# Half units of the down projection at new places, bf16 transposes of the normalised rows, and GpSimd's scaling passes inside the mixer, in a fused hybrid layer on eight cores

## The chip, the cores and the metric

The kernel runs on the eight cores of one Trainium2 chip. Each core computes one stream of 4096 frames and one sample of 64 frames; the cores share nothing but the chip. A core has five engines with queues of their own: TensorE (PE in the profile, PEld its weight loads), VectorE (DVE), ScalarE (ACT), GpSimd (POOL) and SyncE (SP). They meet through semaphores only. The metric is the device time of the slowest core in microseconds; the kernel before takes 1674.08 us, the median of three runs.

## What is computed

One layer of a streaming encoder: two token mixers (a state-space recurrence and windowed attention) read one projection, a common output projection follows, then LayerNorm, SwiGLU and LayerNorm.

```python
proj = einsum('bld,de->ble', x, w_in)          # [z | x, B, C | dt | q | k | v]
xbc = silu(causal depthwise conv of width 4)   # xs, bm, cm
dt = softplus(dt_raw + dt_bias);  a = -exp(a_log);  cum = cumsum(dt * a)   # per block
decay = exp(cum_l - cum_s) for s <= l
y = (cm bm^T * decay) (xs dt) + cm s_prev * exp(cum) + d_skip * xs
s = exp(cum_end) * s_prev + bm^T (xs dt exp(cum_end - cum))
g = y * silu(z);  y = g * rsqrt(mean(g^2) + eps) * w        # gated norm, two groups
o = softmax over a window of 3 chunks, ALiBi bias, one sink per head
out = concat(y, o) @ w_out
h = layer_norm(alpha * x + out) * ln1_g + ln1_b
y = layer_norm(alpha * h + (silu(h @ w_gate) * (h @ w_up)) @ w_down) * ln2_g + ln2_b
```

## The kernel before

The 4096 frames go in eight tiles of 512, tiles 1 to 8, each of four blocks of 128 rows; tile 0 is the sample. The list `ORDER` names every step as (name, tile, index). Each engine's program walks this one list and issues its own part of each step, so the list sets the order in every queue. An engine that waits keeps all that is behind it in its queue waiting.

One period of the list holds the second half of tile t-1 and the first half of tile t:

- **Projections** of tile t: `z`, `q`, `k`, `v`, `dt`, `x` on TensorE (L808 to L865), evicted by ScalarE and VectorE. Among them stand the end of tile t-1's mixer (`oa 3`, the statistics `os`, the normalisation `ob` on ScalarE at L1234), the transposes `ht` of the normalised rows into `hT` (L995), and the second LayerNorm of tile t-2 (`la`, `lb`).
- **Feed-forward** of tile t-1: `gu`, 352 matmuls on `hT` (L1016) into banks of PSUM; ScalarE and VectorE make `act` (L1251, L1539). The convolution of tile t runs beside it on VectorE (`cv`, three taps per channel group, L1368).
- **Mixer** of tile t with the down projection of tile t-1. Per block b: `sc` scores (two, one per KV group), `L` a masked copy of dt * a (L1411 on VectorE, in tiles 0 and 1 L694 on GpSimd), `seg` segment sums from it, `fa` transposes of x and B, `pv` attention times values, `MT` decay times C B^T (L1442), `ya` the block's output (L943), `st` its state, `bb` the gate and the squares, `gn` the gated norm (L1485, two halves), `mt` transposes into `mix`, `oa` the output projection (L986), `os` the statistics of the first LayerNorm. The steps of a block lag by fixed numbers of slots. GpSimd makes the root of the gated norm in `bb` (L700, L703) and of the LayerNorm in `os` (L625 to L629).
- **Half units** `dn`: the down projection is cut into 32 half units of 11 matmuls (L1048, two make one accumulator of 128 rows by 256 columns). They stand between the mixer's steps, by the numbers in `before_stage`. Their accumulators alternate between banks 0 and 1: the first half of a unit waits until VectorE has added the unit before last into the rows (L1554). That pass stands in VectorE's queue where the second half of the unit stands in the list.

The mixer's other results take PSUM in pairs of banks. `two` hands out three pairs in turn, and the claim waits for the eviction of what was in the pair three claims earlier.

The first LayerNorm's gain and bias are applied twice. In the eviction of `ht` they are per partition (`G1C`, `B1C`); for the residual, GpSimd multiplies and adds them in the rows (`ha`, `affine`, L633 and L635), after the last `ht`. `lb` uses the same two lines for the second LayerNorm and then stores y.

Of the kernel before, what the change touches and what calls it, by code (L numbers as in the profile page):

```python
# [1680 lines left out]
```

## Time and profile before

| what | value |
|---|---|
| median of three runs | 1674.08 us (1673.66 to 1674.6) |
| the profiled execution | 1676.31 us |
| its span on the slowest core | 1674.7 us |
| spans of the eight cores | 1656.5 to 1674.8 us |
| TensorE busy | 1551.9 us, 93% |
| VectorE busy | 1030.0 us, 62% |
| ScalarE busy | 618.9 us, 37% |
| GpSimd busy | 495.4 us, 30% |

All rows are of core 5, the slowest. A row of the order of time has the start in us, the time from its start to the end of its last instruction, engine, line, operation, output<-input by the program's names, shapes, and the number of merged instructions; in square brackets the idle time of the engine ahead of it and what ended that. The names: `sb_hb` rows of x, h and y, `sb_xT` x transposed and, in the mixer, several small operands, `sb_sgf` and `sb_F` buffers for sums, `sb_pre` the convolution's input and later the decay, `sb_S` the state, `bank` PSUM. Matmul ends are modelled.

### The profile page before, as it was taken

To read this page: it belongs to the slowest core of one execution; us is meant where nothing else is said; L and a number is where in the kernel's file an instruction comes from. 1 tells how busy PE (TensorE), PEld (TensorE's weight loads), DVE (VectorE), ACT (ScalarE), POOL (GpSimd) and SP (SyncE) were. 2 spreads that over 40 slices of the span, in tenths; PEclk is the share of its full clock that TensorE was granted. 3 is DMA by queue.
4 is the path that set the end of the run, shared out by engine and by line. 5 is a ranking of instruction groups with operands and counts; after the bars stand their busy time and mean duration, and the time that the engine had idled before them with its cause. 6 is when DMAs were issued, how large, how long until landed. Compare 5 with 4: busy or idle time off the path is not lost.

```text
span 1674.7 us, 32331 instructions; the slowest of 8 cores (1656.5 to 1674.8 us)
## 1 busy us (share of the span) xinstructions
PE 1551.9 (93%) x11048; PEld 961.8 (57%) x11048; DVE 1030.0 (62%) x1598; ACT 618.9 (37%) x1104; POOL 495.4 (30%) x512
## 2 busy tenths in 40 slices
PE   6778999799999999999999999999998999997996
PEld 4544555576447754576447754576447754575455
DVE  3768374575657667586647667586647657485214
ACT  3535332344334443344334443344334443344110
POOL 1123042123900164013801174012800164013803
PEclk9867799899999999999999999999999999998999
DMA  9999379854664354633564354633664445522643
GB/s 200 220 199 128 77 162 212 162 136 125 206 199 106 113 164 152 170 108 115 189 199 109 109 161 154 170 109 103 200 198 94 116 140 166 168 72 81 201 127 112
DMA packets 70834, 248.25 MB, mean 148 GB/s; under 512 B 8912, under 2 KB 9936, under 8 KB 70198
## 3 DMA queue, kind: packets, MB, share of 16 engines
q1 hardware_dynamic: 56528, 196.86, 38.8%
q0 software_dynamic: 13856, 48.79, 16.5%
q8 instruction: 95, 1.56, 0.4%
q14 instruction: 61, 0.50, 0.1%
q10 hardware_dynamic: 294, 0.54, 0.1%
HBM read 245.17 MB, written 39.87 MB: 170 GB/s over the span
## 4 chain that ended last, share of the span: by engine, by line
PE 83%; DVE 7%; issue 4%; DMA 2%; ACT 2%; POOL 1%; DVEq 0%; SPq 0%; ACTq 0%; POOLq 0%
PE bank L1016 36%; PE bank L1048 16%; PE bank L821 7%; PE bank L986 7%; PE bank L808 3%; PE bank L995 2%; PE bank L914 1%; DVE sb_l L1292 1%; PE bank L837 1%; DMA sb_slot<-wp 1%; PE bank L936 1%; PE bank L788 1%; DVE sb_F L1368 1%; PE bank L850 1%; DMA sb_hb<-x 1%
## 5 line engine op out<-in xcount | busy, mean ns | idle before, releaser
L1016 PE MATMUL bank<-sb_hT,sb_slot 128*128 128x512 bf16 x2816 | 614.5, 381 | 3.0 <-DVE sb_hT L1518 2.1
L1016 PEld LDWEIGHTS bank<-sb_hT,sb_slot 128*128 128x128 bf16 x2816 | 275.4, 98 | 335.6 <-issue 15.4
L1048 PE MATMUL bank<-sb_slot,sb_act 128*128 128x256 bf16 x2816 | 334.0, 275 | 15.3 <-DMA sb_slot<-wp 7.6
L1048 PEld LDWEIGHTS bank<-sb_slot,sb_act 128*128 128x128 bf16 x2816 | 273.3, 99 | 54.2 <-issue 21.7
L1539 DVE TENSOR_TENSOR sb_act<-sb_sgf,bank 128x512 bf16<-128x512 f32 x176 | 118.2, 684 | 263.6 <-PE bank L1016 251.3
L1368 DVE SCALAR_TENSOR_TENSOR sb_F<-sb_pre,sb_cf,sb_F 128x512 f32<-128x512 bf16 x192 | 246.6, 1284 | 16.6 <-ACT sb_F L1149 2.7
L1251 ACT ACTIVATE sb_sgf<-bank 128x512 f32<-128x512 f32 x176 | 105.0, 597 | 409.7 <-PE bank L1016 368.1
L821 PE MATMUL bank<-sb_xT,sb_slot 128*128 128x512 bf16 x704 | 159.5, 384 | 0.0
L633 POOL TENSOR_TENSOR sb_hb<-sb_hb,sb_cf 128x1024 f32<-128x1024 f32 x61 | 152.2, 2495 | 20.4 <-ACT sb_hb L1262 19.8
L635 POOL TENSOR_TENSOR sb_hb<-sb_hb,sb_cf 128x1024 f32<-128x1024 f32 x61 | 151.6, 2485 | 9.1 <-POOL sb_hb L633 0.4
L986 PE MATMUL bank<-sb_wout,sb_mix 128*128 128x512 bf16 x528 | 123.1, 388 | 2.5 <-DVE sb_sgf L1453 2.4
L700 POOL TENSOR_SCALAR sb_rms<-sb_rss 128x2 f32<-128x2 f32 x33 | 6.3, 190 | 385.8 <-ACT sb_gn L1223 385.8
L625 POOL TENSOR_SCALAR sb_l<-sb_l 128x1 f32<-128x1 f32 x66 | 16.0, 242 | 346.5 <-DVE sb_l L1294 345.3
L821 PEld LDWEIGHTS bank<-sb_xT,sb_slot 128*128 128x128 bf16 x704 | 69.4, 99 | 80.7 <-issue 9.1
L1554 DVE SCALAR_TENSOR_TENSOR sb_hb<-sb_hb,bank 128x256 f32<-128x256 f32 x128 | 52.7, 415 | 65.0 <-PE bank L1048 64.8
L1509 DVE SCALAR_TENSOR_TENSOR sb_hb<-sb_hb,bank 128x1024 f32<-128x1024 f32 x32 | 39.1, 1221 | 79.3 <-PE bank L986 79.3
L986 PEld LDWEIGHTS bank<-sb_wout,sb_mix 128*128 128x128 bf16 x528 | 51.8, 99 | 61.9 <-issue 14.1
L1292 DVE BATCH_NORM_STATS2 sb_l<-sb_hb 128x6 f32<-128x512 f32 x128 | 81.8, 681 | 2.4 <-issue 1.5
L651 POOL DMA_DIRECT2D sb_hT<-x x28 | 15.2, 557 | 221.9 <-PE bank L1016 221.9
L1229 ACT COPY sb_mix<-bank 128x1024 bf16<-128x1024 bf16 x33 | 33.4, 1012 | 99.4 <-PE bank L977 99.2
L808 PE MATMUL bank<-sb_slot,sb_xT 128*128 128x256 bf16 x512 | 60.2, 280 | 2.6 <-ACT sb_mix L1229 1.3
L1234 ACT ACTIVATE sb_hb<-sb_hb,sb_l 128x1024 f32<-128x1024 f32 x32 | 39.7, 1240 | 50.6 <-POOL sb_l L629 50.6
(257 smaller groups left out, 1902.0 us busy)
## 6 DMA issues: line engine op xcount, KB each, us to landing
sb_slot<-wscr SPq DMA_DIRECT2D x287, 512.0 KB, 4.7
sb_hb<-x SPq DMA_DIRECT2D x32, 512.0 KB, 9.8
y<-sb_hb POOLq DMA_DIRECT2D x32, 512.0 KB, 4.3
sb_slot<-wp POOLq DMA_DIRECT2D x25, 512.0 KB, 10.6
wscr<-sb_slot SPq DMA_DIRECT2D x25, 512.0 KB, 10.3
sb_slot<-wscr SPq DMA_DIRECT2D x28, 384.0 KB, 6.6
sb_hT<-x POOLq DMA_DIRECT2D x28, 256.0 KB, 9.5
wscr<-wp POOLq DMA_DIRECT2D x14, 512.0 KB, 13.2
```

Of the source, the lines that this page charges most:

```text
L633: e.tensor_tensor(out=dst[:], in0=dst[:], in1=cfc(gcol, 1024), op=ALU.mult).then_inc(mine, 1)
L635: e.tensor_tensor(out=dst[:], in0=dst[:], in1=cfc(bcol, 1024), op=ALU.add).then_inc(mine, 1)
L808: m = e.matmul(pt[:, (bb - b) * 256:(bb - b + 1) * 256], x_of(t, kc, bb), sl[:, kc, :], start=kc == 0, stop=kc == 7)
L821: m = e.matmul(pt[:, 0:T], sl[:, kc, cols(cc)], xT[:, kc, :] if t else xT_s[:, kc, :], start=kc == 0, stop=kc == 7)
L986: m = e.matmul(bank(k + dh), mix[par][:, kc, :], wout[:, kc, dh * 512:(dh + 1) * 512], start=kc == 0, stop=kc == 7)
L1016: m = e.matmul(pt, sl[:, kc, cols(jj)], hT[:, kc, :], start=kc == 0, stop=kc == 7)
L1048: m = e.matmul(pt[:, 0:256], act_b[:, f, cols(b)], w_, start=f == 0, stop=f == 21)
L1251: e.activation(out=sg[jj], in_=bank(BK[("gu", t, j, 0)]), func=AF.Silu).then_inc(EV[("gu", t, j, 0)][0], 1)
L1292: e.bn_stats(out=s["st"][:, hh * 6:(hh + 1) * 6], in_=src[:, hh * 512:(hh + 1) * 512]).then_inc(mine, 1)
L1368: e.scalar_tensor_tensor(out=acc[a][:, 0:T], in0=pre_of(t)[:, i, k:k + T], scalar=cf[:, CW + i * 4 + k:CW + i * 4 + k + 1], in1=acc[a][:, ...
L1539: e.tensor_tensor(out=act_b[:, j, :], in0=sg[jj], in1=bank(BK[("gu", t, j, 1)]), op=ALU.mult).then_inc(EV[("gu", t, j, 1)][0], 1)
L1554: e.scalar_tensor_tensor(out=h, in0=h, scalar=ALPHA, in1=bank(BK[("dn", t, u)])[0:p1, 0:256], op0=ALU.mult, op1=ALU.add).then_inc(EV[("dn" ...
```

## The change

1. **Rows of tiles 2 to 7.** GpSimd's `ha` now runs behind `ob`. ScalarE casts the scaled rows of a block to bf16 (`hc`, into `UPP`, which is free by then as `hrow`), and `ht` makes eight 128x128 bf16 transposes per step, four steps in place of eight, behind the third x projection. The evictions become plain copies of 1024 columns, without gain and bias. `ha` of blocks 0 and 1 stands in the mixer, behind the `bb` of blocks 2 and 3; `ha` of blocks 2 and 3 stands among the projections. Tiles 0, 1 and 8 keep the f32 transposes.
2. **`L`** of blocks 1 to 3 goes from VectorE to GpSimd in tiles 2 to 8.
3. **Half units** have new places; `dn 0` waits for product 10 instead of 21, and `dn 1` for 21.
4. The bank pairs start anew at each mixer and the products' banks at each `gu`; two memsets of `xT` go from `halo` to the convolution's step 4.

```diff
+        hrow = UPP[:].rearrange("p a b -> p (a b)").rearrange("p (b c) -> p b c", b=4)
+        def cast_rows(t):
+            return 1 < t < LAST
...
+            if cast_rows(t - 1):
+                u, late = t - 1, norm2(t - 2)
+                with_proj = {("z", t, 0): [("ob", u, 2), ("ha", u, 2)], ("z", t, 1): [("oa", u, 3)],
+                             ("q", t, 0): [("os", u, 3), ("la",) + late[0]],
+                             ("q", t, 1): [("ob", u, 3), ("ha", u, 3), ("la",) + late[1]],
...
+                             ("x", t, 2): [("hc", u, 3)] + [("ht", u, c) for c in range(4)],
+                             ("x", t, 3): [("lb",) + p for p in late[2:]]}
...
-            before_stage = {"dtb": 3, "ya": 1, "oa": 1, "pv": 1, "mt": 3}
+            before_stage = {"dtb": 4, "ya": 1, "pv": 1, "mt": 3}
+            before_item = {("seg", t, 0): 1, ("pv", t, 0): 2, ("ya", t, 0): 2, ("seg", t, 1): 1}
...
+                if cast_rows(t):
+                    for b in range(2):
+                        main.insert(main.index(("bb", t, b + 2)) + 1, ("ha", t, b))
...
-                elif st == "L" and t < 2:
+                elif st == "L" and (t < 2 or i):
...
                 elif st == "ha":
-                    e.wait_ge(*((pe_ht, no("ht", t, 7)) if t else (pe_hts, 1)))
+                    if cast_rows(t):
+                        e.wait_ge(act_n1, no("ob", t, i))
+                    else:
+                        e.wait_ge(*((pe_ht, no("ht", t, 7)) if t else (pe_hts, 1)))
...
+                    if t > 1 and i == 0:
+                        rot["pair"] = 2
                     k = two(("sc", t, i), 2 if gb < 2 else 3)
...
+                    if cast_rows(t):
+                        if i == 0:
+                            e.wait_ge(act_hc, 4 * (t - 1))
+                        for c in range(2):
+                            for b in range(4):
+                                m = e.transpose(pt.bitcast(BF16)[:, cols(4 * c + b)], hrow[:, b, cols(2 * i + c)],
+                                                ident_b)
...
                     if i == 0:
+                        e.wait_ge(*EV[("gu", t, 10, 1)])
+                    if i == 1:
                         e.wait_ge(*EV[("gu", t, 21, 1)])
...
+                elif st == "hc":
+                    e.wait_ge(pe_ya, g0(t) + 4)
+                    e.wait_ge(pool_h, HN[(t, i)])
+                    e.copy(out=hrow[:, i, :], in_=hb[t % 2][i][:]).then_inc(act_hc, 1)
```

Three places in the queues show what is moved. TensorE, the second half of a mixer, before. The piece begins behind block 3's `pv`: three half units (11 matmuls each), block 2's `mt` (two rows), one half unit, `ya` of block 3 (three rows), one half unit, `oa` of block 2 (16 matmuls).

```order
L1048 MATMUL bank<-sb_slot,sb_act 128x256 x33
L975 MATMUL bank<-sb_idb,sb_gn 128x128 x4
L977 MATMUL bank<-sb_idb,sb_att 128x128 x4
L1048 MATMUL bank<-sb_slot,sb_act 128x256 x11
L943 MATMUL bank<-sb_xT,sb_idb 128x512
L945 MATMUL bank<-sb_xdt,sb_pre 128x64 x8
L952 MATMUL bank<-sb_Sb,sb_up 128x256 x2
L1048 MATMUL bank<-sb_slot,sb_act 128x256 x11
L986 MATMUL bank<-sb_wout,sb_mix 128x512 x16
```

The same place after; lines are those of the changed kernel.

```order
L1086 MATMUL bank<-sb_slot,sb_act 128x256 x33
L1002 MATMUL bank<-sb_idb,sb_gn 128x128 x4
L1004 MATMUL bank<-sb_idb,sb_att 128x128 x4
L1086 MATMUL bank<-sb_slot,sb_act 128x256 x11
L970 MATMUL bank<-sb_xT,sb_idb 128x512
L972 MATMUL bank<-sb_xdt,sb_pre 128x64 x8
L979 MATMUL bank<-sb_Sb,sb_up 128x256 x2
L1013 MATMUL bank<-sb_wout,sb_mix 128x512 x16
```

The first three half units are now `dn 23` to `dn 25`, the one ahead of `ya` is `dn 26`, and none stands ahead of `oa`.

GpSimd in the same stretch, before: the root of block 2 (two rows), the root of block 1's LayerNorm (three rows), the root of block 3.

```order
L700 TENSOR_SCALAR sb_rms1<-sb_rss1 128x2
L703 TENSOR_TENSOR sb_rrs1<-sb_rms1,sb_cf 128x2
L625 TENSOR_SCALAR sb_l11<-sb_l11 128x1
L627 TENSOR_TENSOR sb_l11<-sb_l11,sb_cf 128x1
L629 TENSOR_SCALAR sb_l11<-sb_l11 128x1
L700 TENSOR_SCALAR sb_rms0<-sb_rss0 128x2
L703 TENSOR_TENSOR sb_rrs0<-sb_rms0,sb_cf 128x2
```

After:

```order
L716 TENSOR_TENSOR sb_L<-sb_cf,sb_dtA 128x1024
L722 TENSOR_SCALAR sb_rms1<-sb_rss1 128x2
L725 TENSOR_TENSOR sb_rrs1<-sb_rms1,sb_cf 128x2
L655 TENSOR_TENSOR sb_hb00<-sb_hb00,sb_cf 128x1024
L657 TENSOR_TENSOR sb_hb00<-sb_hb00,sb_cf 128x1024
L647 TENSOR_SCALAR sb_l11<-sb_l11 128x1
L649 TENSOR_TENSOR sb_l11<-sb_l11,sb_cf 128x1
L651 TENSOR_SCALAR sb_l11<-sb_l11 128x1
L722 TENSOR_SCALAR sb_rms0<-sb_rss0 128x2
L725 TENSOR_TENSOR sb_rrs0<-sb_rms0,sb_cf 128x2
L655 TENSOR_TENSOR sb_hb01<-sb_hb01,sb_cf 128x1024
L657 TENSOR_TENSOR sb_hb01<-sb_hb01,sb_cf 128x1024
```

`L` of block 3 stands ahead of block 2's root; behind each of the two roots stand the two scaling passes of a block, 128 rows by 1024 columns, ahead of the next roots.

TensorE among the projections, before: `k`, then transposes of f32 rows (`L995`) between `v` (`L850`), `dt` (`L865`) and the x projection (`L821`), and the first products.

```order
L843 MATMUL bank<-sb_xT,sb_slot 128x512 x8
L995 MATMUL bank<-sb_cf,sb_hb 128x128 x8
L850 MATMUL bank<-sb_slot,sb_xT 128x128 x32
L995 MATMUL bank<-sb_cf,sb_hb 128x128 x8
L865 MATMUL bank<-sb_wdt,sb_xT 128x8 x32
L995 MATMUL bank<-sb_cf,sb_hb 128x128 x12
L821 MATMUL bank<-sb_xT,sb_slot 128x512 x16
L995 MATMUL bank<-sb_cf,sb_hb 128x128 x4
L821 MATMUL bank<-sb_xT,sb_slot 128x512 x48
L1016 MATMUL bank<-sb_hT,sb_slot 128x512 x352
```

After:

```order
L868 MATMUL bank<-sb_xT,sb_slot 128x512 x8
L875 MATMUL bank<-sb_slot,sb_xT 128x128 x32
L890 MATMUL bank<-sb_wdt,sb_xT 128x8 x32
L846 MATMUL bank<-sb_xT,sb_slot 128x512 x48
L1024 MATMUL bank<-sb_idb,sb_up 128x128 x32
L846 MATMUL bank<-sb_xT,sb_slot 128x512 x16
L1052 MATMUL bank<-sb_hT,sb_slot 128x512 x352
```

The 32 transposes stand in one piece, behind three of the four x groups (48 matmuls), and read the cast rows.

## Rows read from the trace of the kernel before

**Rows 1.** The profile page, its first line.

```profile
span 1674.7 us, 32331 instructions; the slowest of 8 cores (1656.5 to 1674.8 us)
```

**Rows 2.** Busy time by engine in the mixer of tile 5: us (x instructions), clock, DMA.

```profile
878.00:944.00 66.00, 61.92 (x598) 49.25 (x597) 53.22 (x96) 28.51 (x61) 8.68 (x18) 1.00 0.34 98
```

**Rows 3.** Order of time, TensorE, mixer and projections of tile 5, the rows with waits.

```profile
879.44 3.76 PE L1048 MATMUL bank<-sb_slot,sb_act 128*128 128x256 bf16 x33 [0.89 <-DVE sb_act L1539]
...
889.49 0.65 PE L914 MATMUL bank<-sb_Vt,sb_xT 128*128 128x65 bf16 x16 [0.95 <-DVE sb_xT L1434]
...
892.86 0.38 PE L943 MATMUL bank<-sb_xT,sb_idb 128*128 128x512 bf16 x1 [1.08 <-DVE sb_pre L1442]
...
895.53 0.70 PE L936 MATMUL bank<-sb_L,sb_mst_r 128*128 128x512 f32 x2 [0.96 <-DVE sb_sgf L1453]
...
946.31 0.61 PE L788 MATMUL bank<-sb_idb,sb_hT 128*128 128x128 bf16 x8 [0.94 <-ACT sb_mix L1229]
947.23 0.61 PE L788 MATMUL bank<-sb_idb,sb_hT 128*128 128x128 bf16 x8 [0.31 <-issue]
...
970.39 1.06 PE L995 MATMUL bank<-sb_cf,sb_hb 128*128 128x128 f32 x8 [1.08 <-ACT sb_hb L1234]
```

**Rows 4.** The same view: transposes, a half unit, ya, oa and pv.

```profile
904.25 0.39 PE L975 MATMUL bank<-sb_idb,sb_gn 128*128 128x128 bf16 x4
...
905.13 1.36 PE L1048 MATMUL bank<-sb_slot,sb_act 128*128 128x256 bf16 x11
906.34 0.38 PE L943 MATMUL bank<-sb_xT,sb_idb 128*128 128x512 bf16 x1
...
909.09 3.62 PE L986 MATMUL bank<-sb_wout,sb_mix 128*128 128x512 bf16 x16
...
928.99 0.66 PE L914 MATMUL bank<-sb_Vt,sb_xT 128*128 128x65 bf16 x16
```

**Rows 5.** Order of time, VectorE: L of block 0; F1, F2 and gate of block 1.

```profile
884.95 1.22 DVE L1411 TENSOR_TENSOR sb_L<-sb_cf,sb_dtA 128x1024 fp32r<-128x1024 f32 x1 [0.69 <-DVE sb_cumt L1403]
...
907.27 0.69 DVE L1449 TENSOR_TENSOR sb_F<-bank,sb_edt 128x512 f32<-128x512 f32 x1 [0.24 <-PE bank L952]
908.07 0.69 DVE L1453 TENSOR_TENSOR sb_sgf<-bank,sb_F 128x512 f32<-128x512 f32 x1
...
911.67 0.68 DVE L1478 TENSOR_TENSOR sb_F<-sb_sgf,sb_uz 128x512 f32<-128x512 f32 x1
```

**Rows 6.** The same view: gated norm, block 1's statistics, the down projection's pass.

```profile
931.00 0.87 DVE L1485 SCALAR_TENSOR_TENSOR sb_gn<-sb_F,sb_rrs,sb_cf 128x256 bf16<-128x256 f32 x2
...
932.92 1.28 DVE L1292 BATCH_NORM_STATS2 sb_l<-sb_hb 128x6 f32<-128x512 f32 x2
...
934.43 0.40 DVE L1554 SCALAR_TENSOR_TENSOR sb_hb<-sb_hb,bank 128x256 f32<-128x256 f32 x1
```

**Rows 7.** Order of time, GpSimd: an L, a root's end, two scaling passes.

```profile
131.55 1.92 POOL L694 TENSOR_TENSOR sb_L<-sb_cf,sb_dtA 128x1024 fp32r<-128x1024 f32 x1
...
913.97 0.69 POOL L703 TENSOR_TENSOR sb_rrs<-sb_rms,sb_cf 128x2 f32<-128x2 f32 x1
...
1000.11 2.37 POOL L633 TENSOR_TENSOR sb_hb<-sb_hb,sb_cf 128x1024 f32<-128x1024 f32 x1
1002.62 2.63 POOL L635 TENSOR_TENSOR sb_hb<-sb_hb,sb_cf 128x1024 f32<-128x1024 f32 x1
```

**Rows 8.** Order of time, VectorE beside them: S scaling, one tap alone, two taps.

```profile
131.94 2.09 DVE L1459 TENSOR_TENSOR sb_S<-sb_S,sb_edt 128x512 f32<-128x512 f32 x1
...
999.31 0.75 DVE L1368 SCALAR_TENSOR_TENSOR sb_F<-sb_pre,sb_cf,sb_F 128x512 f32<-128x512 bf16 x1
1000.17 5.62 DVE L1368 SCALAR_TENSOR_TENSOR sb_F<-sb_pre,sb_cf,sb_F 128x512 f32<-128x512 bf16 x2
```

**Rows 9.** Order of time, TensorE, a wait in the mixer of tile 8.

```profile
1515.30 0.63 PE L967 MATMUL bank<-sb_cf,sb_S 128*128 128x128 f32 x4 [2.14 <-DVE sb_S L1465]
```

**Rows 10.** Busy time by engine behind that wait; the last but two is the clock.

```profile
1516.00:1519.60 3.60, 3.60 (x20) 2.59 (x18) 3.05 (x7) 0.00 (x0) 0.00 (x0) 0.53 0.19 73
```

More of the change, by code:

```diff
@@ L358, in build @@
                 side += hts[:4] + lbs[:1] + hts[4:6] + lbs[1:2] + hts[6:] + lbs[2:] if t < NT else hts + lbs
-                if t > 2:
+                if t > 2 and not cast_rows(t - 1):
                     side += [("ha", t - 1, b) for b in range(4)]
-            proj = first_projections() if t == 1 else projections(t) if t < NT else []
             if t == 2:
@@ L367, in build @@
             else:
-                ORDER += interleave(proj[:-1], side, 1) + proj[-1:] if proj else side
+                if cast_rows(t - 1):
+                    for item in proj:
+                        ORDER += [item] + with_proj.get(item, [])
+                else:
+                    ORDER += interleave(proj[:-1], side, 1) + proj[-1:] if proj else side
             conv = []
@@ L413, in build @@
                 for item in main:
-                    n = before_stage.get(item[0], 0)
+                    n = before_item.get(item, before_stage.get(item[0], 0))
                     ORDER += queue[:n] + [item]
                     queue = queue[n:]
-                    if item[0] == "L" and item[2] == 0:
-                        ORDER += queue[:2]
-                        queue = queue[2:]
                     if item == ("seg", t, 1) and queue:
@@ L1235, in act_program @@
                                  scale=s["rstd"]).then_inc(act_n1, 1)
+                elif st == "hc":
+                    e.wait_ge(pe_ya, g0(t) + 4)
+                    e.wait_ge(pool_h, HN[(t, i)])
+                    e.copy(out=hrow[:, i, :], in_=hb[t % 2][i][:]).then_inc(act_hc, 1)
+                elif st == "ht" and i % 2 == 0 and cast_rows(t):
+                    e.wait_ge(pe_ht, no("ht", t, i))
+                    e.copy(out=hT[:, 2 * i:2 * i + 2, :].rearrange("p c t -> p (c t)"),
+                           in_=bank(BK[("ht", t, i)]).bitcast(BF16)).then_inc(EV[("ht", t, i)][0], 1)
                 elif st == "ht" and i % 2 == 0:
@@ L1515, in dve_program @@
                     l1n[0] += 3
+                elif st == "ht" and i % 2 == 1 and cast_rows(t):
+                    e.wait_ge(pe_ht, no("ht", t, i))
+                    e.tensor_copy(out=hT[:, 2 * i:2 * i + 2, :].rearrange("p c t -> p (c t)"),
+                                  in_=bank(BK[("ht", t, i)]).bitcast(BF16)).then_inc(EV[("ht", t, i)][0], 1)
                 elif st == "ht" and i % 2 == 1:
```

47 lines of the change are left out of this document (27 added, 20 removed).

## The prediction, made before the changed kernel was run

> **What bounds the kernel now.** I read the page first, then the busy time of the stages, then TensorE's own waits, then VectorE and GpSimd around them. All times are of the profiled execution, core 5, in the period whose feed-forward products run from 802 to 878 us; "the mixer" is the stretch behind it, here tile 5's. The profile's span is 1674.7 us [rows 1], the execution took 1676.3, the median of the runs is 1674.1; I sum against the 1676.3 and take 2.2 off at the end. In the mixer TensorE is busy for 61.9 of 66 us at full clock while VectorE is busy for 53.2 [rows 2]: TensorE is the bound, and what it loses is in short waits for one VectorE or ScalarE result. In this tile they are 0.89, 0.95, 1.08, 0.96, 0.94 and 0.31 us in and behind the mixer, and 1.08 us for the normalised rows ahead of the first transposes [rows 3]. A printed length runs 0.15 us past the step of the stream: half a unit of the down projection prints 1.36 us, and the next group starts 1.21 us after it [rows 4]. So each wait costs 0.15 us more than it prints.
>
> **What the change takes away, per tile.** (1) Transposes: eight f32 ones print 1.06 us [rows 3], less 0.15 that is 0.114 each; four bf16 ones print 0.39 [rows 4], so 0.06 each. 32 of them: 3.6 us become 1.9, a gain of 1.7. (2) The wait of 1.08 us goes, as the transposes move behind three quarters of the x projection. Their new condition is later (GpSimd's two passes over the last block, 4.9 us with the gap between, then a cast by ScalarE, some 1.2 us), but v, dt and three groups of x stand between, each x group as long as the 16 matmuls of oa, 3.5 us [rows 4]: 12 us and more. I cost it at nothing, with up to 2 us per tile if that cover fails. The casts and the four larger evictions run on ScalarE and VectorE beside these projections. (3) The five short waits of the mixer and the two at the x transposes: `dn 0` no longer waits for the last product, and half units now stand where the 0.95, 1.08, 0.96 and 0.94 us were. With 0.15 us each, (2) and (3) give 6.21 + 7 x 0.15 = 7.2 us. Sum of gains: **8.9 us per tile**, on TensorE's path.
>
> **What it puts in their place.** Half units are only moved, so each place that one leaves is open again. I walked TensorE and VectorE through the new order with the steps of the rows.
> (a) seg 0 comes 885.7 by TensorE's steps (878.4, five half units of 1.2 us, three groups of 0.4 to 0.45). The L of block 0, on VectorE, ended at 886.2 [rows 5] and moves by 0.2 us with its sums: wait **0.85**.
> (b) L of blocks 1 to 3 goes to GpSimd: 1.92 us [rows 7] for VectorE's 1.22 [rows 5]. L 1 starts as VectorE comes to block 0's scaling by the decay, an operation with two SBUF inputs; if that is held, pv 0 waits 1.3. It is a tie, so I take **0.65** (0 to 1.3).
> (c) `dn 12` needs the accumulator that `dn 9` frees, whose VectorE pass now stands behind block 0's gate. From ya's start, F1 starts 0.93 us later, the gate 5.33 [rows 4, 5], the pass ends 0.6 + 0.42 after that, TensorE sees it 0.45 later: 6.8. TensorE is there after 5.9: **0.9**.
> (d) oa 0 and oa 1 lose the half unit ahead of them. They take the bank pair that ya used, free when its sum F2 ends: 906.34 to 908.76 [rows 4, 5], 0.27 more to be seen, so 2.69 after ya's start. Without the half unit TensorE is there after 1.54: 1.15 twice, **2.3**. Before, oa started at 2.75, just behind.
> (e) `dn 26` now stands ahead of ya 3. It needs the accumulator of `dn 22/23`, which VectorE frees at 934.43 + 0.40, behind the gated norm (L1485), MT 3 and the statistics of block 1 [rows 6]. That is 6.3 us after pv 3's start at 928.99 with latency, and TensorE is there after 4.5 (pv 0.5, three half units, mt 0.45): **1.8**, with nothing held. Before, it stood behind ya 3 and was not late.
> (f) GpSimd's passes. Block 0's two multiply/add passes, 2.37 us each, stand directly behind block 2's root, block 1's behind block 3's; behind them in GpSimd's queue are the roots of the first LayerNorm and of block 3. The root ends 3.0 us after the gate starts [rows 5, 7]. In my walk that is 1.4 us before VectorE comes to the gated norm of that block. The profile has no pass of GpSimd beside a gated norm. The nearest rows are these: the S scaling, two SBUF inputs, started with GpSimd's L under way and took 2.09 us, to 0.56 after L's end [rows 7, 8]; two taps of the convolution, 0.75 us when alone, took 5.62 together beside two passes, one let through after each pass, while the second pass grew from 2.37 to 2.63 [rows 7, 8]. So a pass under way holds such an operation to its end. The gated norm is two of them, MT is a third. The first half is held 0.9 us by the first pass. If the second pass goes in between the halves, the second half waits 2.2 more. By the taps, which alternate with the passes, I take that it does. mt 2 and `dn 26` then wait 4.7 in place of (e)'s 1.8: **2.9** more (0 to 2.9). At block 3 mt 3 has only three half units as cover: it waits 3.75 (0 if nothing is held, 1.6 if only the first half is), and `dn 30` behind the later statistics 0.6 (0.25): **4.35**.
> The Trainium skill, SBUF — State Buffer, section "SBUF: two separate sides", calls the port pair of VectorE and GpSimd an exclusive lock, held for the whole instruction by the one that starts first, and names VectorE operations with two SBUF inputs against a GpSimd operation that reads SBUF. By that rule the second pass, ready 0.14 us after the first, takes the lock before the second half of the gated norm, and this case comes out as I sum it; the 2.09 us agree with it.
> Sum of new waits: 0.85 + 0.65 + 0.9 + 2.3 + 1.8 + 2.9 + 4.35 = **13.75 us per tile**.
>
> **What costs nothing.** Two memsets go from behind the last product to the middle of the convolution. The scaling passes leave the stretch behind 1000 us, where they stretch the taps; TensorE runs its products there without a gap, so what the taps win is hidden. The second LayerNorm's passes and the y stores start some 4 us later; the loads that wait for those stores stand behind all the products of the tile.
>
> **The sum.** 13.75 - 8.9 = +4.85 us, in six tiles (2 to 7): +29 us. Tile 8's mixer has the new places without the scaling passes and comes out within 2 us. 1676.3 + 29 - 2.2 = **1703 us**.
>
> **The rivals.**
> A: *Only the first half is held.* The two halves of the gated norm have no wait between them, unlike the taps; if VectorE keeps its turn, (f) at block 2 falls to 0.8 and at block 3 to 1.6 + 0.6. New waits 0.85 + 0.65 + 0.9 + 2.3 + 1.8 + 0.8 + 2.2 = 9.5, net +0.6, six times +3.5: **1677 us**.
> B: *No hold reaches the gated norm; faster.* If a pass does not hold these operations, or they get in ahead of it, (b) and (f) vanish but for 0.25 at `dn 30`: new waits 0.85 + 0.9 + 2.3 + 1.8 + 0.25 = 6.1, net -2.8, six times -17: **1657 us**. It decides at one place, block 2's gated norm, by whether its two halves take 0.87 us together, as now [rows 6], or 2 and more. For it: VectorE's passes from PSUM are not held, and VectorE is rid of three L per tile. Against it: [rows 7, 8].
> C: *The clock falls as well.* TensorE ran at full clock through this mixer [rows 2]. Behind a wait of 2.14 us late in the run [rows 9] the granted clock was 0.53 for the next 3.6 us [rows 10], that is 1.2 GHz in most of it. Two waits of 3.7 us or more per tile would then cost up to 2 x 1.7 us on top: 1703 + 20 = **1723 us**. Against it: while TensorE waits for VectorE anyway, part of that is hidden.
> D: the change does not do what it says, and the bf16 transposes wait for the casts: up to 2 us per tile on any of these.
>
> **How the numbers follow.** Forecast 0.46, A 0.22, B 0.26, C 0.06; D is spread over them. About 0.2%, 3.3 us, is what a measurement of this kernel can tell from no change. A lies on that bound: I give half of it to "same", most of the rest to "slower". Faster: B and a little of A, 0.28. Same: 0.12. Slower: forecast, C and the rest of A, 0.60. The range reaches from B with a little more luck in (b) and (d), 1653, to between the forecast and C, 1713. The forecast's own range, by (b) and (f), is 1690 to 1713.
>
> **What would show it.** In the changed profile: the transposes for tiles 2 to 7 in some 1.9 us, without the 1.08 us ahead of them; the waits of [rows 3] gone, or moved to seg 0, `dn 12`, oa 0, oa 1, `dn 26`, mt 3; the gated norms of blocks 2 and 3 beside GpSimd's passes at 3 us and more for both halves; the distance from the first scores to z grown from 72 to some 80 us, from z to the products shrunk by 3. I am wrong if the gated norms keep 0.87 us (B), or if only one half is held (A), or if `dn 26` and oa find their banks free.

## The result, and the profile of the changed kernel

The changed kernel is slower: median 1720.9 us against 1674.5 us for the kernel before in the same set of runs. The ratio, which leaves slow executions of either kernel out, is 1.024 (95% interval 1.018 to 1.030); the two medians alone give 1.028. The forecast was 1703 us with a range of 1653 to 1713. The sign is as forecast; the size is not, and the time lies 8 us above the range. The one rival that lies near it is C, the forecast with the clock falling as well: 1723 us, with a chance of 0.06.

The profiled execution took 1718.3 us. The first lines of its page, its chain, and its groups of the gated norm and of the down projection:

```profile
span 1717.2 us, 32339 instructions; the slowest of 8 cores (1702.8 to 1717.2 us)
...
PE 1566.5 (91%) x11048; PEld 962.3 (56%) x11048; DVE 973.7 (57%) x1565; ACT 635.7 (37%) x1116; POOL 519.0 (30%) x533
...
PE 74%; DVE 15%; issue 5%; ACT 2%; DMA 1%; POOL 1%; DVEq 0%; SPq 0%; ACTq 0%; POOLq 0%
...
L1086 PE MATMUL bank<-sb_slot,sb_act 128*128 128x256 bf16 x2816 | 341.8, 279 | 22.9 <-DVE sb_hb L1603 17.3
...
L1530 DVE SCALAR_TENSOR_TENSOR sb_gn<-sb_F,sb_rrs,sb_cf 128x256 bf16<-128x256 f32 x66 | 71.1, 1116 | 0.3 <-DVE sb_spare L1516 0.3
```

On the chain that ended last VectorE now has 15%, where it had 7% before. One half of a gated norm now takes 1116 ns on average over all 66; before, two took 0.87 us [rows 6]. The half units (L1086 here, L1048 before) lost 17.3 us to waits for the pass that frees an accumulator.

TensorE in order of time, core 7, the mixer of tile 5 and the projections behind it, the rows with waits (they answer to [rows 3]):

```profile
912.80 0.71 PE L963 MATMUL bank<-sb_L,sb_mst_r 128*128 128x512 f32 x2 [0.54 <-DVE sb_L L1456]
...
925.63 1.36 PE L1086 MATMUL bank<-sb_slot,sb_act 128*128 128x256 bf16 x11 [0.23 <-DVE sb_hb L1603]
...
935.68 3.61 PE L1013 MATMUL bank<-sb_wout,sb_mix 128*128 128x512 bf16 x16 [0.96 <-DVE sb_sgf L1498]
...
949.88 3.61 PE L1013 MATMUL bank<-sb_wout,sb_mix 128*128 128x512 bf16 x16 [0.96 <-DVE sb_sgf L1498]
...
961.16 0.38 PE L1002 MATMUL bank<-sb_idb,sb_gn 128*128 128x128 bf16 x4 [1.65 <-DVE sb_gn L1530]
...
964.02 2.27 PE L1086 MATMUL bank<-sb_slot,sb_act 128*128 128x256 bf16 x11 [2.25 <-DVE sb_hb L1603]
...
978.01 0.59 PE L1002 MATMUL bank<-sb_idb,sb_gn 128*128 128x128 bf16 x4 [3.03 <-DVE sb_gn L1530]
...
1008.09 1.89 PE L846 MATMUL bank<-sb_xT,sb_slot 128*128 128x512 bf16 x8 [0.18 <-DVE sb_ks L558]
1010.44 7.07 PE L846 MATMUL bank<-sb_xT,sb_slot 128*128 128x512 bf16 x32 [0.47 <-DVE sb_Vt L1383]
1018.34 1.95 PE L1024 MATMUL bank<-sb_idb,sb_up 128*128 128x128 bf16 x32 [0.83 <-ACT sb_up L1277]
```

In this order they are seg 0, `dn 12`, oa 0, oa 1, mt 2, `dn 26`, mt 3, then two x projections, which wait for the evictions of k and v, and the bf16 transposes. The half unit at 964.02 takes 2.27 us where the one at 925.63 takes 1.36. The windows of busy time say why (the last number but two is the granted clock):

```profile
964.20:967.60 3.40, 3.40 (x23) 2.37 (x22) 0.01 (x1) 1.24 (x1) 0.73 (x2) 0.52 0.02 5
967.60:971.00 3.40, 3.40 (x16) 1.47 (x15) 2.58 (x4) 0.43 (x3) 0.00 (x0) 0.98 0.01 2
974.00:978.00 4.00, 0.98 (x10) 0.65 (x8) 4.00 (x3) 0.00 (x0) 3.34 (x2) 0.99 0.00 0
978.00:981.40 3.40, 3.38 (x29) 3.15 (x30) 2.38 (x6) 1.93 (x2) 1.07 (x3) 0.50 0.00 0
981.40:985.00 3.60, 3.60 (x41) 3.15 (x40) 1.31 (x5) 1.01 (x1) 0.00 (x0) 1.00 0.02 5
```

TensorE runs at 1.2 GHz for 3.4 us behind the two waits of 1.65 and 2.25 us, and again behind the one of 3.03 us, and at 2.4 GHz between. In each of tiles 3 to 7, on all eight cores, it spends 6.8 to 10.2 us at 1.2 GHz. Before, the whole mixer stood at 1.00 [rows 2].

VectorE and GpSimd there, in order of time, first VectorE:

```profile
957.27 3.64 DVE L1530 SCALAR_TENSOR_TENSOR sb_gn<-sb_F,sb_rrs,sb_cf 128x256 bf16<-128x256 f32 x2
960.84 1.21 DVE L1487 TENSOR_TENSOR sb_pre<-sb_pre,sb_cbm 128x1024 bf16<-128x1024 f32 x1
...
973.08 4.68 DVE L1530 SCALAR_TENSOR_TENSOR sb_gn<-sb_F,sb_rrs,sb_cf 128x256 bf16<-128x256 f32 x2
```

```profile
955.79 2.35 POOL L655 TENSOR_TENSOR sb_hb<-sb_hb,sb_cf 128x1024 f32<-128x1024 f32 x1
958.29 2.34 POOL L657 TENSOR_TENSOR sb_hb<-sb_hb,sb_cf 128x1024 f32<-128x1024 f32 x1
...
972.64 2.35 POOL L655 TENSOR_TENSOR sb_hb<-sb_hb,sb_cf 128x1024 f32<-128x1024 f32 x1
975.14 2.34 POOL L657 TENSOR_TENSOR sb_hb<-sb_hb,sb_cf 128x1024 f32<-128x1024 f32 x1
```

The two halves together end 0.28 us behind the second pass each time: 957.27 + 3.64 = 960.91 against 960.63, and 977.76 against 977.48. Both halves are held, as forecast.

**Where the 42.4 us between the spans of these two cores lie.** From the first gate/up product of one tile to that of the next, the slowest core of each (5 before, 7 after): tile 2 +10.5, tiles 3 to 7 +8.4, +7.0, +5.6, +8.1, +7.7, tile 8 -2.2, and +0.5 ahead of and -3.2 behind them. Executions differ by some 10 us in their first 200 us (before, the first gate/up product stands between 193.2 and 202.5 us by core), so the experiments are read by the period of tile 4, from tile 3's first gate/up product to tile 4's, which agrees between the cores of a run within 1 us: 188.0 us before, 195.0 after.

### The profile page after: what moved, and what is told of

The parts are those of the page before. It is cut to its first block, busy times and chain, and to the rows that moved or that the text cites. A ratio compares the mean times of both kernels' runs of the same rounds, so it can differ in the third digit from the quotient of the medians.

```text
span 1717.2 us, 32339 instructions; the slowest of 8 cores (1702.8 to 1717.2 us)
## 1 busy us (share of the span) xinstructions
PE 1566.5 (91%) x11048; PEld 962.3 (56%) x11048; DVE 973.7 (57%) x1565; ACT 635.7 (37%) x1116; POOL 519.0 (30%) x533
## 4 chain that ended last, share of the span: by engine, by line
PE 74%; DVE 15%; issue 5%; ACT 2%; DMA 1%; POOL 1%; DVEq 0%; SPq 0%; ACTq 0%; POOLq 0%
PE bank L1052 35%; PE bank L1086 14%; PE bank L1013 6%; PE bank L846 4%; PE bank L833 3%; DVE sb_gn L1530 3%; DVE sb_l L1338 3%; PE bank L813 1%; DVE sb_F L1494 1%; PE bank L862 1%; PE bank L941 1%; DMA sb_slot<-wp 1%; PE bank L963 1%; DVE sb_uq L1376 1%; PE bank L1024 1%
## 5 line engine op out<-in xcount | busy, mean ns | idle before, releaser
L1086 PE MATMUL bank<-sb_slot,sb_act 128*128 128x256 bf16 x2816 | 341.8, 279 | 22.9 <-DVE sb_hb L1603 17.3
L1086 PEld LDWEIGHTS bank<-sb_slot,sb_act 128*128 128x128 bf16 x2816 | 277.3, 100 | 67.4 <-issue 31.3
L1419 DVE SCALAR_TENSOR_TENSOR sb_F<-sb_pre,sb_cf,sb_F 128x512 f32<-128x512 bf16 x192 | 197.0, 1026 | 16.7 <-ACT sb_F L1187 2.3
L655 POOL TENSOR_TENSOR sb_hb<-sb_hb,sb_cf 128x1024 f32<-128x1024 f32 x61 | 144.0, 2360 | 88.8 <-ACT sb_hb L1272 69.9
L657 POOL TENSOR_TENSOR sb_hb<-sb_hb,sb_cf 128x1024 f32<-128x1024 f32 x61 | 147.0, 2409 | 8.7
L1013 PEld LDWEIGHTS bank<-sb_wout,sb_mix 128*128 128x128 bf16 x528 | 52.0, 101 | 79.8 <-issue 33.9
L716 POOL TENSOR_TENSOR sb_L<-sb_cf,sb_dtA 128x1024 fp32r<-128x1024 f32 x26 | 52.0, 2001 | 141.8 <-PE bank L963 118.7
L1530 DVE SCALAR_TENSOR_TENSOR sb_gn<-sb_F,sb_rrs,sb_cf 128x256 bf16<-128x256 f32 x66 | 71.1, 1116 | 0.3 <-DVE sb_spare L1516 0.3
```

The source lines that it names most:

```text
L655: e.tensor_tensor(out=dst[:], in0=dst[:], in1=cfc(gcol, 1024), op=ALU.mult).then_inc(mine, 1)
L657: e.tensor_tensor(out=dst[:], in0=dst[:], in1=cfc(bcol, 1024), op=ALU.add).then_inc(mine, 1)
L716: e.tensor_tensor(out=L.bitcast(F32R), in0=tri_f.unsqueeze(1).broadcast_to([128, 8, 128]), in1=dtA[:, ix(t, i), :].unsqueeze(2).broadcast_ ...
L1013: m = e.matmul(bank(k + dh), mix[par][:, kc, :], wout[:, kc, dh * 512:(dh + 1) * 512], start=kc == 0, stop=kc == 7)
L1086: m = e.matmul(pt[:, 0:256], act_b[:, f, cols(b)], w_, start=f == 0, stop=f == 21)
L1419: e.scalar_tensor_tensor(out=acc[a][:, 0:T], in0=pre_of(t)[:, i, k:k + T], scalar=cf[:, CW + i * 4 + k:CW + i * 4 + k + 1], in1=acc[a][:, ...
```

## The experiments

Three theories stood. T, the forecast's mechanism with C: the passes hold the gated norms, the holds make TensorE wait, and these waits drop its clock. R1: the clock falls for another reason. R2: the new places of the half units are the cause. Periods are of tile 4; the ratio is to the kernel before on the same chip. Periods can be compared across chips: g1 and g2 are one kernel on two chips, and both have 183.0 us.

| run | period, us | ratio (95% interval) |
|---|---|---|
| before / changed | 188.0 / 195.0 | 1.024 (1.018 to 1.030) |
| e1_passes_late | 186.3 | 1.001 (0.996 to 1.007) |
| e2_old_places | 192.4 | none; one execution took 1702.6 us |
| e3_both | 188.1 | 1.001 (0.998 to 1.003) |
| e4_filled | 192.4 | 1.015 (1.008 to 1.021) |
| f1_cast | 185.4 | 0.991 (0.990 to 0.993) |
| f2_oa_unit | 185.7 | 0.993 (0.991 to 0.994) |
| f3_L_dve | 186.7 | 0.995 (0.993 to 0.997) |
| f4_one_pass | 190.6 | 1.011 (1.009 to 1.013) |
| h1_old_L_dve | 187.0 | 0.999 (0.993 to 1.005) |
| g1_from_mt, g2_again | 183.0 | 0.981 (0.980 to 0.982), g2 |

**e1_passes_late.** GpSimd's passes over blocks 0 and 1 leave the gated norms.

```diff
-                        main.insert(main.index(("bb", t, b + 2)) + 1, ("ha", t, b))
+                        main.insert(main.index(("os", t, 2)) + 1 + b, ("ha", t, b))
```

> The changed kernel, with GpSimd's passes over blocks 0 and 1 behind the root for block 2's second statistics (behind all gated norms) in place of behind the gated norms' roots. Theory (the passes hold the gated norms, and the waits this makes on TensorE drop its clock): both gated norms of blocks 2 and 3 back at 0.9 us for two halves; the waits ahead of mt 2, dn 26 and mt 3, together 6.5 us per tile, fall to the 1.8 us of dn 26's new place or somewhat more; no stretch at half clock is left in the mixers of tiles 2 to 7 (3.4 us per tile back); period 195.0 - 4.6 - 3.4 = 187 us, time 1721 - 6 x 8 = 1673 us. Rival 1 (the clock falls for another reason, such as the bf16 transposes or the other new waits): the waits shrink, the half-clock stretches stay, 1693 us. Rival 2 (the gated norms are late for another reason): no change, 1719 to 1722 us.

The period fell by 8.7 us to 186.3. VectorE, the gated norms of blocks 2 and 3 of tile 5 (core 5):

```profile
931.34 0.87 DVE L1530 SCALAR_TENSOR_TENSOR sb_gn<-sb_F,sb_rrs,sb_cf 128x256 bf16<-128x256 f32 x2
...
942.72 0.87 DVE L1530 SCALAR_TENSOR_TENSOR sb_gn<-sb_F,sb_rrs,sb_cf 128x256 bf16<-128x256 f32 x2
```

They are back at 0.87 us, and the mixer's window is at full clock throughout, as are tiles 3 to 7 on all eight cores:

```profile
878.70:949.60 70.90, 66.48 (x656) 53.25 (x654) 51.52 (x96) 31.55 (x64) 17.71 (x26) 1.00 0.32 91
```

R1 falls. Of the three waits one of 1.29 us is left, ahead of `dn 26`. Where the moved passes now run, 946.6 to 956.3 us, they still hold VectorE, in three copies of k and v from SBUF to SBUF; this one takes 2.26 us, before 0.19:

```profile
951.60 2.26 DVE L1355 COPY sb_ks<-sb_ks 64x128 bf16<-64x128 bf16 x1
```

But TensorE has no new wait there: from z to the products this kernel and the changed one both take 39.21 us. With the passes moved, a tile is 1.7 us shorter than before the change. The ratio does not show this: the executions behind it spread from 1665.5 to 1687.2 us, more than the 10 us that six tiles give. f1_cast and f3_L_dve contain this edit, and their ratios lie below 1.

**e2_old_places.** The half units back, the passes left where the change put them.

```diff
-            before_stage = {"dtb": 4, "ya": 1, "pv": 1, "mt": 3}
-            before_item = {("seg", t, 0): 1, ("pv", t, 0): 2, ("ya", t, 0): 2, ("seg", t, 1): 1}
+            before_stage = {"dtb": 3, "ya": 1, "oa": 1, "pv": 1, "mt": 3}
+            before_item = {}
...
-                    if item == ("seg", t, 1) and queue:
+                    if item == ("L", t, 0) or item == ("seg", t, 1) and queue:
...
-                ORDER += xts[:2] + queue[:1] + xts[2:] + queue[1:]
+                ORDER += interleave(queue[:-2], xts) + queue[-2:] if len(queue) > 2 else xts + queue
```

> The changed kernel with the half units of the down projection at the places they had before; the passes over blocks 0 and 1 stay behind the roots. Theory: the waits at oa 0 and oa 1 (0.96 each) and at seg 0 and dn 12 go, those of before at pv, ya and seg (0.8 to 0.95, 1.08, 0.96) come back; the gated norms of blocks 2 and 3 stay held (3 us and more for both halves), mt 2 and mt 3 wait some 2.8 us each, dn 26 no longer waits; half-clock stretches stay, as the holds make the long waits: 1716 us (1708 to 1720). Rival (the places, above all dn 26's, make the waits that drop the clock): the half-clock stretches go, 1696 us.

The holds stayed. On core 5 the clock did not fall in the period of tile 4. VectorE, the two gated norms (core 4), and the period's window (core 5):

```profile
755.92 3.60 DVE L1530 SCALAR_TENSOR_TENSOR sb_gn<-sb_F,sb_rrs,sb_cf 128x256 bf16<-128x256 f32 x2
769.36 3.46 DVE L1530 SCALAR_TENSOR_TENSOR sb_gn<-sb_F,sb_rrs,sb_cf 128x256 bf16<-128x256 f32 x2
```

```profile
621.30:813.70 192.40, 181.24 (x1289) 110.08 (x1288) 116.05 (x183) 76.66 (x132) 60.16 (x60) 1.00 0.45 143
```

In other tiles it did fall. These are windows of tile 5, first on core 5, behind pv 0's wait of 2.29 us, which e3_both has too, then on core 7, behind mt 3's wait of 1.80 us:

```profile
890.00:910.00 20.00, 16.10 (x149) 12.61 (x148) 12.61 (x23) 7.41 (x17) 4.01 (x5) 0.91 0.45 94
```

```profile
950.00:970.00 20.00, 17.96 (x157) 14.51 (x155) 8.05 (x16) 8.25 (x10) 7.82 (x7) 0.91 0.35 123
```

Over tiles 3 to 7 of the eight cores, 27 of 40 have one such stretch, 20 of them behind pv 0 and 7 behind mt 3. So both expectations missed, and R2's is right in part: the holds cost 4.3 us per tile by themselves (192.4 against 188.1 in e3_both, which has the same places), and the new places beside them make the falls regular (6.8 to 10.2 us at 1.2 GHz in every tile, in place of 3.4 us in most), but a fall does not need them. In the new places `dn 26` stands behind mt 2, and its wait of 2.25 us follows the 1.65 us after 0.45 us of transposes; in the old places the two gated norms make waits of at most 1.8 us each.

**e3_both.** The edits of e1 and e2 together.

> Both edits: old places of the half units and the passes over blocks 0 and 1 behind all gated norms. What is left of the change are the bf16 transposes with their casts, L of blocks 1 to 3 on GpSimd and the split wait of dn 0. Theory: full clock through the mixers, waits of before at pv, ya, seg and mt, none at dn 0 (0.89 + 0.15 saved), transposes 1.7 us shorter, their wait of 1.08 + 0.15 gone, and new waits of 1.5 + 0.45 in the projections: 1.9 us per tile less than before, 1674 - 6 x 1.9 = 1663 us (1658 to 1670). Rival (L on GpSimd or the casts cost what the rest wins): 1674 us or more.

188.1 us, no faster than before, where 186 was expected. Most of the difference is made at one place, term (b). TensorE, VectorE and GpSimd around pv 0 (core 7, tile 5):

```profile
894.13 0.65 PE L941 MATMUL bank<-sb_Vt,sb_xT 128*128 128x65 bf16 x16 [2.29 <-DVE sb_xT L1479]
```

```profile
891.09 2.19 DVE L1476 TENSOR_TENSOR sb_xT<-sb_xdt,sb_edt 128x512 bf16<-128x512 bf16 x1 [0.17 <-DVE sb_xdt L1470]
```

```profile
890.84 1.89 POOL L716 TENSOR_TENSOR sb_L<-sb_cf,sb_dtA 128x1024 fp32r<-128x1024 f32 x1 [6.46 <-PE bank L963]
```

GpSimd's L of block 1 starts 0.25 us ahead of VectorE's scaling of block 0 and holds it: 2.19 us for 0.69, and pv 0 waits 2.29 us where it waited 0.95 [rows 3].

**h1_old_L_dve.** As e3_both, with L of blocks 1 to 3 on VectorE.

```diff
-                elif st == "L" and (t < 2 or i):
+                elif st == "L" and t < 2:
...
-                elif st == "L" and t > 1 and i == 0:
+                elif st == "L" and t > 1:
```

> As e3_both (old places, passes late), and L of blocks 1 to 3 back on VectorE, so that of the change only the bf16 transposes with their casts and the split wait of dn 0 are left. Theory (term (b): in the old places GpSimd's L of block 1 holds VectorE's scaling of block 0 and so pv 0): the wait of 2.29 us ahead of pv 0 falls to 0.8 as before the change, the period from 188.1 to 186.7 us. Rival (that wait has another cause, or VectorE's longer work takes its place): 188 us or more.

187.0 us, so 1.1 of the missing 2 us are this hold. The wait ahead of pv 0 (core 5, tile 4) is down to 0.80 us:

```profile
687.79 0.65 PE L941 MATMUL bank<-sb_Vt,sb_xT 128*128 128x65 bf16 x16 [0.80 <-DVE sb_xT L1479]
```

**e4_filled.** Work in place of the waits, all else as in the changed kernel.

```diff
-                    for c in range(4):
+                    for c in list(range(4)) * (9 if 2 < t < LAST and i == 2 else 1):
                         e.transpose(pt[:, cols(c)], gn[par][:, cols(c)], ident_b)
...
+                    again = {24: 1, 28: 2}.get(i, 0) if 1 < t < LAST - 1 else 0
-                    for f in range(11 * half, 11 + 11 * half):
+                    for f in list(range(11)) * again + list(range(11 * half, 11 + 11 * half)):
...
+                            again -= f == 10
```

> The changed kernel with useless work of TensorE put where it waits: in the mixers of tiles 3 to 7 the first half of unit 24 is done twice and that of unit 28 three times (1.2 us each time), and the first four transposes of mt 2 nine times (1.8 us more). The result is the same. Theory (a wait of TensorE drops the clock): the waits ahead of mt 2, dn 26 and mt 3 shrink to 0.7 us or less each, the half-clock stretches behind them go, and though TensorE does 5.4 us more work per tile each of these five tiles gets 3 us shorter: 1721 - 5 x 3 = 1706 us (1702 to 1712). Rival (the clock falls for another reason): the half-clock stretches stay and the time is 1719 to 1730 us.

TensorE does 5.4 us more per tile, and the period falls from 195.0 to 192.4 us. TensorE in tile 5's mixer (core 1), the three places, and the mixer's window:

```profile
944.78 2.17 PE L1002 MATMUL bank<-sb_idb,sb_gn 128*128 128x128 bf16 x36 [0.49 <-DVE sb_gn L1533]
...
947.65 1.36 PE L1087 MATMUL bank<-sb_slot,sb_act 128*128 128x256 bf16 x11 [0.47 <-DVE sb_hb L1606]
...
960.13 0.38 PE L1002 MATMUL bank<-sb_idb,sb_gn 128*128 128x128 bf16 x4 [0.78 <-DVE sb_gn L1533]
```

```profile
888.30:965.30 77.00, 72.30 (x720) 58.02 (x718) 58.34 (x96) 31.56 (x64) 24.25 (x28) 1.00 0.34 85
```

The waits shrink by 1.16 + 1.78 + 2.25 = 5.2 us, the work grows by 5.4: alone that would add 0.2. The 2.6 us that the tile won, and this 0.2, are the clock, which stays up in tiles 3 to 7 on all eight cores. The gated norms are held as before; what is changed is only whether TensorE waits or works. This is the direct evidence for C.

**f4_one_pass.** Block 0's passes stay at block 2's gated norm; block 1's go behind the second statistics.

```diff
-                        main.insert(main.index(("bb", t, b + 2)) + 1, ("ha", t, b))
+                        main.insert(main.index(("os", t, 2) if b else ("bb", t, 2)) + 1, ("ha", t, b))
```

> The changed kernel with GpSimd's passes over block 1 behind the root of block 2's statistics; those over block 0 stay beside block 2's gated norm. Theory (each long wait drops the clock by itself): the waits of 1.64 ahead of mt 2 and 2.25 ahead of dn 26 stay, that of 2.9 ahead of mt 3 goes, and one of the two half-clock stretches per tile goes with it (1.7 us): period 195.0 - 3.05 - 1.7 = 190.2 us. Rival 1 (both stretches come from the first two waits): 192. Rival 2 (none without the third): 188.5.

190.6 us. The waits of block 2 are as in the changed kernel, that at mt 3 is gone, and one half-clock stretch is left, behind block 2 (core 5, tile 5):

```profile
940.23 2.17 PE L1086 MATMUL bank<-sb_slot,sb_act 128*128 128x256 bf16 x11 [2.25 <-DVE sb_hb L1603]
```

```profile
942.00:946.00 4.00, 4.00 (x24) 2.19 (x23) 2.11 (x4) 0.65 (x1) 0.00 (x0) 0.75 0.01 2
946.00:957.00 11.00, 10.76 (x112) 8.98 (x111) 7.20 (x14) 4.47 (x8) 5.60 (x7) 1.00 0.00 0
```

Of the 4.4 us won some 3 are the wait at mt 3 (2.6 to 3.0 in tiles 4 and 5, and 0.15), the rest is its stretch at half clock. Rival 2 (188.5) and rival 1 (192) lie further off than T (190.2).

**f3_L_dve.** As e1_passes_late, with h1's edit of L.

> As e1_passes_late, and L of blocks 1 to 3 back on VectorE. Theory (VectorE sets TensorE's waits, and in these places GpSimd's L holds nothing that is waited for): VectorE has 1.22 us more in each of three blocks, and some of it reaches TensorE: period 187.5 to 189 us against 186.35. Rival (term (b): L on GpSimd holds VectorE's operations with two SBUF inputs): period 185 to 186.

186.7 us, between my 187.5 and the rival's 186: in the new places GpSimd's L wins 0.4 us per tile, less than I expected, and TensorE does not wait for what it holds.

**f1_cast.** As e1_passes_late, with ScalarE's last cast ahead of its second scaling of the rows.

```diff
-                             ("x", t, 0): [("hc", u, 2), ("lb",) + late[0]], ("x", t, 1): [("lb",) + late[1]],
-                             ("x", t, 2): [("hc", u, 3)] + [("ht", u, c) for c in range(4)],
+                             ("x", t, 0): [("hc", u, 2), ("lb",) + late[0]], ("x", t, 1): [("hc", u, 3), ("lb",) + late[1]],
+                             ("x", t, 2): [("ht", u, c) for c in range(4)],
```

> As e1_passes_late, and ScalarE's cast of block 3 ahead of its second application of the second LayerNorm's scale in place of behind it. Theory: the wait of 0.83 us ahead of the transposes in each of tiles 2 to 7 goes, the period of a tile falls from 186.35 to 185.4 us (six tiles: -6 us). Rival: the evictions of the x projection, which then stand behind the cast, are late in its place: 186.3.

185.4 us, with no wait left ahead of the transposes: the 0.83 us were the cast's place in ScalarE's queue.

**f2_oa_unit.** As e1_passes_late, with the half unit ahead of ya 3 put ahead of oa 0 (`("oa", t, 0): 1, ("ya", t, 3): 0`).

> As e1_passes_late, and the half unit that stands ahead of ya 3 put ahead of oa 0, so all units from there to mt 2 move by one place. Theory (terms (d) and (e) of the prediction are prices of these places): the waits at oa 0 (0.96) and ahead of ya 3 (1.29) go, with 0.15 each 2.5 us per tile: period 183.8 us. Rival (ya 3 and oa 1 to 3 are late by VectorE's chain anyway): 186 us.

185.7 us, 0.6 won and not 2.5. The two waits that went came back one place on, at `dn 22` and at oa 2; the middle row is oa 1, which the edit does not touch (TensorE, core 5, tile 5):

```profile
908.20 1.36 PE L1086 MATMUL bank<-sb_slot,sb_act 128*128 128x256 bf16 x11 [0.85 <-DVE sb_hb L1603]
912.07 3.61 PE L1013 MATMUL bank<-sb_wout,sb_mix 128*128 128x512 bf16 x16 [0.96 <-DVE sb_sgf L1498]
...
923.65 3.61 PE L1013 MATMUL bank<-sb_wout,sb_mix 128*128 128x512 bf16 x16 [0.85 <-ACT sb_mix L1267]
```

**g1_from_mt and g2_again.** As f1_cast, with one half unit ahead of oa 0 and of oa 1, taken from the three ahead of mt 1 and mt 2; g2 is the same kernel once more, for its time.

```diff
-            before_item = {("seg", t, 0): 1, ("pv", t, 0): 2, ("ya", t, 0): 2, ("seg", t, 1): 1}
+            before_item = {("seg", t, 0): 1, ("pv", t, 0): 2, ("ya", t, 0): 2, ("seg", t, 1): 1, ("oa", t, 0): 1, ("oa", t, 1): 1,
+                           ("mt", t, 1): 2, ("mt", t, 2): 2}
```

> As f1_cast, with one half unit put ahead of oa 0 and one ahead of oa 1, each taken from the three ahead of mt 1 and mt 2; the second of dn 22/23 then also comes ahead of block 2's gated norm on VectorE, so that the accumulator of dn 26 is free early. Theory (terms (d) and (e) are prices of the places): the waits of 0.96 at oa 0 and oa 1 and of 1.29 ahead of dn 26 go, and mt 1 and mt 2 wait some 0.2 us each, as the gated norm's end lies 1.1 us ahead of them in f1_cast: period 185.4 - 3 = 182.4 us, time 1650 - 6 x 3 = 1632 us. Rival (VectorE's chain from block to block sets the pace, so a wait taken away comes back at the next place, as the 0.86 us at dn 22 and 0.85 us at oa 2 did in f2_oa_unit): 184.5 to 185.4 us, 1645 to 1650 us.

> The kernel of g1_from_mt once more, for its time against the kernel before. Its period was 183.0 us against 188.1 before, in six tiles 30 us less, and the last tile some 2 to 3 us shorter: ratio 0.980 (0.978 to 0.983). If what it wins in its steady tiles were lost outside them: 0.985 or more.

183.0 us, and 1632.7 against 1664.9 us on the same chip: ratio 0.981 (0.980 to 0.982), the fastest kernel of this study. TensorE's waits in tile 5's mixer in g2_again (core 1, from the view of who waits for whom; us in total, times, longest):

```profile
PE bank L964 <- DVE sb_xT L1480: 0.6, 1, 0.6
PE bank L964 <- DVE sb_L L1457: 0.5, 1, 0.5
PE bank L1087 <- DVE sb_hb L1604: 0.2, 1, 0.2
```

## Why the prediction missed

By its own steps, in us per tile; the measured waits are those of tile 5 above, each with the 0.15 that the prediction adds to a printed wait.

| step | forecast | measured |
|---|---|---|
| (a) seg 0 | 0.85 | 0.69 |
| (b) L on GpSimd, pv 0 | 0.65 (0 to 1.3) | 0 |
| (c) `dn 12` | 0.9 | 0.38 |
| (d) oa 0, oa 1 | 2.3 | 2.22 |
| (e), (f) at block 2: mt 2, `dn 26` | 4.7 | 4.20 |
| (f) at block 3: mt 3, `dn 30` | 4.35 | 3.18 |
| sum of new waits in the mixer | 13.75 | 10.67 |
| waits of before in the mixer, gone | -6.0 | -6.0 |
| transposes and the wait ahead of them | -2.9 | -2.9 |
| new waits in the projections (D is 0.98 of it) | 0 | +1.9 |
| TensorE at half clock | 0 | +3.4 |
| net | +4.85 | +7.1 |

The 3.4 us are worked out: two stretches of 3.4 us at half the clock, if none of that is hidden. The last row agrees with the 7.0 us of tile 4. (Tile 5 itself grew by 5.6 only, as before the change it lost 0.94 us more ahead of its gate/up products.)

**The step that failed** is the sum itself: it had waits of 4.7 and 4.35 us per tile in it, and left out what such waits do to the clock. That stood as rival C, at 0.06, and the range ended half way to it. [rows 9, 10] had shown one wait of 2.14 us with 1.2 GHz behind it, so by my own rows the clock belonged into the forecast: C was not another way for the change to go but the next link of the same chain. The reason that I gave against it, that TensorE waits for VectorE there anyway, hides little: e4_filled got back 2.8 of the 3.4 us. It is luck that the mixer itself came out as forecast: from the first scores to z tile 4 took 71.8 us before and takes 79.8 now, where the prediction said some 80. The new waits are some 3 us shorter than in my sum, and the clock fills the gap.

**(f), the holds,** was right in mechanism and in kind: both halves of the gated norm are held to the end of the second pass (3.64 and 4.68 us for 0.87), so A and B fall, and e1_passes_late shows that nothing else made them late. By size block 3 was put 1.2 us too high. The Trainium skill, SBUF — State Buffer, section "SBUF: two separate sides", has the operation that starts first keep the port pair for its whole length; the traces agree in both orders. In e3_both L came first and the scaling took 2.19 us. In the changed kernel the scaling came first, and L took 2.27 us for 1.89, as VectorE's row and GpSimd's (core 7) show:

```profile
913.54 0.69 DVE L1476 TENSOR_TENSOR sb_xT<-sb_xdt,sb_edt 128x512 bf16<-128x512 bf16 x1 [0.17 <-DVE sb_xdt L1470]
```

```profile
913.73 2.27 POOL L716 TENSOR_TENSOR sb_L<-sb_cf,sb_dtA 128x1024 fp32r<-128x1024 f32 x1 [6.45 <-PE bank L963]
```

**(b)** was called a tie and priced in the middle. It fell to VectorE by 0.19 us, so it cost nothing. In the old places the same tie goes the other way and costs its full price: 2.29 - 0.80 = 1.5 us.

**(a), (c), (d), (e)** are where the walk put them; (d) and (e) to 0.5 us ((e) alone is 1.29 + 0.15 = 1.44 us, in e1_passes_late), (c) 0.5 too high. As a whole the new places are worth 1.8 us per tile once the passes are out of the way (186.3 against 188.1 us). Most of that is the hold at pv 0, which they avoid: with L on VectorE in both, they are worth 0.3 us (f3_L_dve 186.7, h1_old_L_dve 187.0).

**(2) and D.** I costed the transposes' new condition at nothing with 12 us of cover. The cover held for GpSimd's passes, but not for the cast's place behind other work in ScalarE's queue: 0.83 us (f1_cast). The waits of 0.47 and 0.18 us for evictions of v and k were not foreseen. From z to the products the stretch shrank by 1.1 us in tile 4 and not by 3. The transposes themselves print 1.95 us where 1.9 was forecast.

**Tile 2** took 10.5 us more, not 4.85. Its mixer holds 40 half units in place of 32; I applied one tile's sum to it without looking. By core, tile 2 took 217.5 to 224.1 us before, 228.8 to 234.5 in the changed kernel and 221.1 to 227.7 in e1_passes_late: some 7 us of the difference go with the passes, and what makes up the other 3.6 was not tried. **Tile 8** came out 2.2 us shorter, at the edge of the 2 us that I gave it.

Two errors thus ran against each other. Had only the waits been summed right, the forecast would have been 3.7 us per tile, some 1696 us; the clock adds 17 to 20 us to that, at 2.8 to 3.4 us per tile.

## What to carry to other kernels

A forecast that contains long waits of TensorE has to carry their clock too: look in the trace for the shortest wait that already has 1.2 GHz behind it, and if the new waits are longer, put the loss into the sum, not among the rivals. Where a GpSimd pass must go beside VectorE's work, put it where TensorE does not wait for what it holds on VectorE, as behind block 2's statistics here; 5 to 17 us earlier the same passes cost 8.7 us per tile. And a half unit of filler is worth its place only if the wait that it fills does not pass on to the next one: f2_oa_unit and g1_from_mt fill nearly the same waits, and won 0.6 and 2.4 us.

## What the runs showed of the hardware that I had not expected

More work made the kernel faster: 5.4 us of useless products per tile took 2.6 us off its period, as TensorE kept 2.4 GHz. And a wait of one and the same length is not always followed by a fall: in e3_both pv 0 waits 2.29 us in each of tiles 3 to 8 (cores 5 and 7). Behind that of tile 4 the clock stays at 1.00, while this one, of tile 7 on core 5, has a stretch at the lower level behind it (first TensorE in order of time, then the windows):

```profile
1258.07 0.77 PE L941 MATMUL bank<-sb_Vt,sb_xT 128*128 128x65 bf16 x16 [2.29 <-DVE sb_xT L1479]
```

```profile
1255.00:1260.00 5.00, 2.71 (x31) 2.05 (x29) 3.90 (x6) 2.15 (x5) 1.67 (x1) 0.84 0.38 71
1260.00:1265.00 5.00, 4.04 (x35) 2.87 (x33) 3.52 (x6) 1.03 (x3) 0.00 (x0) 0.81 0.00 0
```

What decides between the two was not tried. Such a stretch also costs less there: tile 6 of e3_both took 189.6 us on the three cores that have one and 189.1 on the five that have none, where f4_one_pass puts some 1.4 us on one behind a gated norm.
